# Forget gates and shared rope keys as extra columns of the compressed key product, with buffers on multiples of 512 bytes

### Which function is being tuned?

```python
def odd_mixer(x, w_in, fgate_b, q_norm_w, w_uq, kv_norm_w, w_ukv, w_out):
    proj = x @ w_in                        # (256, 1024) @ (1024, 2344)
    cuts = np.cumsum([512, 512, 512, 8, 512, 256]).tolist()
    qf, kf, vf, fl, cq, ckv, kr = jnp.split(proj, cuts, axis=-1)
    log_f = jax.nn.log_sigmoid(fl.astype(F32) + fgate_b)
    fcum = jnp.cumsum(log_f, axis=1).transpose(0, 2, 1)
    o_fox = block_causal_attention(heads(qf, 8), heads(kf, 8), heads(vf, 8), fcum)
    q = heads(rms_norm(cq, q_norm_w) @ w_uq, 8)          # 64 + 32 rope columns a head
    q = jnp.concatenate([q[..., :64], rope_2(q[..., 64:], pos)], axis=-1)
    kv = heads(rms_norm(ckv, kv_norm_w) @ w_ukv, 8)
    k_rope = jnp.broadcast_to(rope_2(kr[:, None], pos), (b, 8, s, 32))
    k = jnp.concatenate([kv[..., :64], k_rope], axis=-1)
    o_mla = block_causal_attention(q, k, kv[..., 64:], None)
    return jnp.concatenate([o_fox, o_mla], axis=-1) @ w_out
```

### What does the change do?

- The F chunk of gates and rope keys is gone; its 40 columns are appended to the 256 of the compressed key product, which comes in two chunks of 4 k-tiles x 296 columns where it was one of 8 x 256.
- VectorE reads gates and rope keys straight from the banks of that product; ScalarE's copy, TensorE's two transposes and their buffer are gone.
- The steps of the odd mixer stand in another order.
- The fixed buffers and the mixers' area begin on multiples of 512 bytes, and small buffers lie behind the large ones; the identity matrix is used as loaded, without a copy by ScalarE into fp32r.

```diff
     t("cq", "odd_w_in_2", 0, 1544, 512, 8, 4)
-    plan.append(("odd", "F", "odd_w_in_2", 0, [(1536, 8), (2312, 32)], 128, 8, 0))
-    t("ckv", "odd_w_in_2", 0, 2056, 256, 8, 8)
+    for k in (0, 4):
+        plan.append(("ckv", "T", "odd_w_in_2", 0, [(2056, 288), (1536, 8)], 296, 4, k))
...
-for _name, _cols in (("ident", 128), ("gain", 8), ("uo", 256), ("gt", 128), ("mask", 256), ("rope", 128),
-                     ("rope2", 64), ("cnt", 64)):
+for _name, _cols in (("uo", 256), ("gt", 128), ("mask", 256), ("rope", 128), ("rope2", 64), ("cnt", 64),
+                     ("ident", 128), ("gain", 8)):
...
+ALIGN = 512
...
 ODD = """
-@cq fills head f0.0
-@ckv t0.0 t0.1 t1.0 forget t1.1 fkcopy lrms0 fsoft t2.0 t2.1 t3.0 +l +l t3.1 t4.0 t4.1 +h t5.0 t5.1 +h latent0 t6.0
-t6.1 t7.0 latent1 t7.1 lrms1 f1.0 qcopy0 f1.1 fcum fcrows +l f2.0 +h latent2 f2.1 kcopy0
-@vf +l t0.0 t0.1 t1.0 s16 t1.1 t2.0 n16 t2.1 s17 t3.0 t3.1 t4.0 krope +h s18 t4.1 t5.0 n17 n18 t5.1 u16 s19 u17 t6.0
-t6.1 +l +h t7.0 t7.1 n19 vfcopy f3.0 p17 +l u18 f3.1 +l u19 +h qcopy1 kcopy1 f4.0 f4.1 p19 s20 +h n20 s21
-@uq t0.0 n21 +h t1.0 t2.0 s22 t3.0 +l u20 t0.1 queries0 t1.1 +h n22 queries1 t2.1 t3.1 u21 +h
...
+@cq fills head
+@ckv t0.0 t0.1 t1.0 t1.1 t2.0 t2.1 lrms0 t3.0 t3.1 t4.0 t4.1 +h t5.0 +l +h +l t5.1 t6.0 t6.1 forget t7.0 t7.1 latent0
+lrms1 +l +h fcrows f0.0 fsoft latent1 f0.1 f1.0 f1.1 fcum +l
+@vf t0.0 kcopy0 t0.1 qcopy0 latent2 t1.0 t1.1 +h t2.0 s16 s17 t2.1 t3.0 t3.1 n16 s18 s19 krope t4.0 n17 u16 t4.1
+vfcopy t5.0 t5.1 t6.0 t6.1 +l u17 n18 +h t7.0 +l t7.1 n19 f2.0 u18 f2.1 +h +h p17 +l qcopy1 u19 f3.0 f3.1
+@uq kcopy1 t0.0 t1.0 s20 +l p19 +h s21 s22 n20 n21 n22 t2.0 t3.0 queries0 t0.1 u20 t1.1 t2.1 +h t3.1 queries1 u21 +h
...
-    fixed = area_at((nc.sbuf_base + 63) // 64 * 64)
+    fixed = area_at((nc.sbuf_base + ALIGN - 1) // ALIGN * ALIGN)
...
-    vecs = fixed.take([128, NVEC])
-    cs_at = fixed.at
-    cs = fixed.take([128, NCST])
-    identr = area_at(cs_at + 4 * CST["ident"]).take([128, 128], F32R)
-    sm = fixed.take([128, 56])
     grow_at = fixed.at
     grow = fixed.take([128, 1024])
     brow_at = fixed.at
     brow = fixed.take([128, 1024])
+    cs = fixed.take([128, NCST])
+    vecs = fixed.take([128, NVEC])
+    sm = fixed.take([128, 56])
     st = fixed.take([128, 64])
     mhalf = fixed.take([128, 2])
-    mix_base = fixed.at
+    mix_base = (fixed.at + ALIGN - 1) // ALIGN * ALIGN
...
-    ident = identr[:].bitcast(F32)
+    ident = cs[:, CST["ident"]:CST["ident"] + 128]
...
-        return [(0, 256 if stage == "ckv" else 512)] if stage in T_BANK or stage == "z1" else [(0, 512), (512, 1024)]
+        return [(0, 296 if stage == "ckv" else 512)] if stage in T_BANK or stage == "z1" else [(0, 512), (512, 1024)]
...
-        def forget():
-            pe.wait_ge(s_fk, 1)
-            pe.wait_ge(s_xl, xl_at(6, 1, 0))
-            for t in range(2):
-                ins = turn(ps[:, 6, t * 40:t * 40 + 40], fk[:, tok(t)], ident[0:40, 0:40])
-            ins.then_inc(s_fgm, 1)
-
...
                 act.wait_ge(s_t, t_end(("cq", "ckv")[x]))
+                if x:
+                    act.wait_ge(s_fin, 2)
...
-            elif name == "fkcopy":
-                act.wait_ge(s_f, F_AT["odd", 0])
-                copy(fk[:], ps[0:40, f_bank("odd", 0), 0:S]).then_inc(s_fk, 1)
...
-            elif kind == "identity":
-                act.wait_ge(s_id, 16)
-                copy(identr[:], cs[:, CST["ident"]:CST["ident"] + 128]).then_inc(s_ident, 1)
...
             elif name == "forget":
-                v80 = ps[:, 6, 0:80].rearrange("p (t c) -> p t c", t=2)
-                dve.wait_ge(s_fgm, 1)
-                dve.own(nc.vector.tensor_copy(krt, v80[:, :, 8:40]))
-                tt(lf[:].rearrange("p (t c) -> p t c", t=2), v80[:, :, 0:8],
+                dve.wait_ge(s_t, t_end("ckv"))
+                tt(lf[:].rearrange("p (t c) -> p t c", t=2), ps[:, 0:2, 288:296],
                    sm[:, 48:56].unsqueeze(1).to_broadcast([128, 2, 8]), ALU.add).then_inc(s_fin, 1)
+                nc.vector.tensor_copy(krt, ps[:, 0:2, 256:288]).then_inc(s_fin, 1)
```

More of the change, by code:

```diff
@@ L177 @@
 ODD = """
-@cq fills head f0.0
-@ckv t0.0 t0.1 t1.0 forget t1.1 fkcopy lrms0 fsoft t2.0 t2.1 t3.0 +l +l t3.1 t4.0 t4.1 +h t5.0 t5.1 +h latent0 t6.0
-t6.1 t7.0 latent1 t7.1 lrms1 f1.0 qcopy0 f1.1 fcum fcrows +l f2.0 +h latent2 f2.1 kcopy0
-@vf +l t0.0 t0.1 t1.0 s16 t1.1 t2.0 n16 t2.1 s17 t3.0 t3.1 t4.0 krope +h s18 t4.1 t5.0 n17 n18 t5.1 u16 s19 u17 t6.0
-t6.1 +l +h t7.0 t7.1 n19 vfcopy f3.0 p17 +l u18 f3.1 +l u19 +h qcopy1 kcopy1 f4.0 f4.1 p19 s20 +h n20 s21
-@uq t0.0 n21 +h t1.0 t2.0 s22 t3.0 +l u20 t0.1 queries0 t1.1 +h n22 queries1 t2.1 t3.1 u21 +h
[L184 to L187, removed]
+@cq fills head
[4 more added lines that the diff above has]
+@uq kcopy1 t0.0 t1.0 s20 +l p19 +h s21 s22 n20 n21 n22 t2.0 t3.0 queries0 t0.1 u20 t1.1 t2.1 +h t3.1 queries1 u21 +h
+@ukv s23 t0.0 +l u22 t1.0 p21 across0.0 kvs0 t0.1 across0.1 +l t1.1
+@odd_out kvs1 n23 across0.2 t0.0 u23 t0.1 across0.3 t1.0 across1.0 t1.1 +h +l across1.1 s24 s25 across1.3 t2.0
+across1.2 +l n24 s26 n25 p23 n26 u24 +h t2.1 u25 s27 rows7 n27 t3.0 p25 u26 s28 s29 n28 u27 s30 s31 e4 n29 n30 n31 p27
+u28 +l t3.1 u29 g4 u30 p29 u31 g5 e5 p31 +h e6 e7 g6 end
 """
@@ L282, in all_steps @@
 def all_steps():
-    out = [("warmup", WARM_START), ("square", 0), ("square", 1), ("identity",), ("scaled0", 0, 0), ("turn0", 0, 0),
+    out = [("warmup", WARM_START), ("square", 0), ("square", 1), ("scaled0", 0, 0), ("turn0", 0, 0),
            ("scaled0", 1, 0), ("full", 0, 0), ("turn0", 1, 0), ("full", 1, 0), ("scaled0", 0, 1), ("turn0", 0, 1),
@@ L482, in program @@
     km = area.take([128, 2, 768])
-    fk, fc, fc2 = early.take([40, S]), early.take([8, S]), early.take([8, S])
+    fc, fc2 = early.take([8, S]), early.take([8, S])
     vm, vf = area.take([128, 2, 512]), area.take([128, 2, 512])
     qh, kh = area.take([66, 8, S]), area.take([66, 8, S])
+    odd_mem = (area.take([128, 4, 384]), area.take([128, 4, 384]), area.take([128, 4, 8]))
     lf = area.take([128, 16])
     f_soft = [area.take([128, 16]) for _ in range(5)]
-    odd_mem = (area.take([128, 4, 384]), area.take([128, 4, 384]), area.take([128, 4, 8]))
     turned_at = area_at(xt_at)
@@ L506, in program @@
     s_f, s_t = sem("s_f_chunk_done"), sem("s_t_chunk_done")
-    s_ident, s_half = sem("s_identity_made"), sem("s_half_made")
+    s_half = sem("s_half_made")
     s_add, s_sq, s_stats, s_pow = sem("s_residual"), sem("s_squared"), sem("s_stats"), sem("s_rsqrt")
@@ L538, in program @@
     s_lrms, s_latm, s_lath = sem("s_latent_normed"), sem("s_latent_turned"), sem("s_latent_hi")
-    s_lat, s_fk, s_fgm, s_fin = sem("s_latent_lo"), sem("s_forget_copied"), sem("s_forget_turned"), sem("s_forget_in")
+    s_lat, s_fin = sem("s_latent_lo"), sem("s_forget_in")
     s_lf, s_fcm, s_fc = sem("s_forget_logs"), sem("s_forget_sums"), sem("s_forget_scaled")
@@ L609, in f_bank @@
         if stage == "odd":
-            return (5, 3, 2, 3, 2)[n]
+            return (3, 2, 3, 2)[n]
         if n < 2:
@@ L621, in f_bank_free @@
         if stage == "odd":
-            return ((s_xl, xl_at(6, 0, 1)), (s_lrms, 2), (s_lrms, 1), (s_qc, 1), (s_kc, 1))[n]
+            return ((s_lrms, 2), (s_lrms, 1), (s_qc, 1), (s_kc, 1))[n]
         q = int(stage[3])
@@ L911, in turn_rows @@
             else:
-                pe.wait_ge(s_ident, 1)
+                pe.wait_ge(s_id, 16)
             if b == 0:
@@ L1056, in latent @@
             bank = (7, 4, 5)[k]
-            pe.wait_ge(*((s_xl, xl_at(6, 1, 1)), (s_xl, xl_at(6, 0, 0)), (s_fk, 1))[k])
+            pe.wait_ge(*((s_xl, xl_at(6, 1, 1)), (s_xl, xl_at(6, 0, 0)), (s_xl, xl_at(6, 0, 1)))[k])
             pe.wait_ge(s_lrms, 2 if k < 2 else 4)
@@ L1063, in latent @@
             ins.then_inc(s_latm, 1)
-        def forget():
-            pe.wait_ge(s_fk, 1)
-            pe.wait_ge(s_xl, xl_at(6, 1, 0))
-            for t in range(2):
-                ins = turn(ps[:, 6, t * 40:t * 40 + 40], fk[:, tok(t)], ident[0:40, 0:40])
-            ins.then_inc(s_fgm, 1)
         def forget_sums():
             pe.wait_ge(s_lf, 1)
-            pe.wait_ge(s_fin, 1)
+            pe.wait_ge(s_xl, xl_at(6, 1, 0))
             mm(ps[0:8, 6, 0:S], lf[:, 0:8], UO, start=True, stop=False)
@@ L1134, in pe_program @@
                 latent(*k)
-            elif kind == "forget":
-                forget()
             elif kind == "fcum":
@@ L1346, in odd_step @@
                 is_k, m = int(name == "kcopy"), k[0]
-                n = 1 + is_k + 2 * m
+                n = is_k + 2 * m
                 act.wait_ge(s_f, F_AT["odd", n])
@@ L1437, in act_program @@
                 heads_hi(k[0] // 16, k[0] % 16)
-            elif kind in ("lrms", "fkcopy", "latent", "fsoft", "queries", "kvs", "across", "qcopy", "kcopy", "vfcopy"):
+            elif kind in ("lrms", "latent", "fsoft", "queries", "kvs", "across", "qcopy", "kcopy", "vfcopy"):
```

(6 more changed lines are left out.)

### Where does the old version spend its time?

One profiled execution on the slowest core, in us unless ns is written; L12 is line 12 of the kernel. 1 busy time (PEld: TensorE's weight loads), 2 busy tenths in 40 slices (PEclk: granted clock), 3 DMA queues, 4 the chain that ended last, 5 costly groups with the idle time before them and its releaser, 6 DMA issues.

```text
span 1243.1 us, 18247 instructions
## 1 busy us (share of the span) xinstructions
PE 1229.6 (99%) x7551; PEld 1080.4 (87%) x7551; DVE 853.1 (69%) x1165; ACT 623.4 (50%) x780; POOL 63.7 (5%) x84
## 2 busy tenths in 40 slices
PE   9999999999999999999999999999999999999997
PEld 9998999888777999988898888888879977888886
DVE  6756878647776787764676787776467567867644
ACT  6445655434556665543575535444327673644430
POOL 0000000000000000000007400000011001000000
PEclk9999999999999999999999999999999999999999
DMA  9655455554543455554542347555426342755530
GB/s 356 238 193 186 170 179 194 203 173 171 183 148 112 163 204 174 193 199 164 186 161 103 136 176 263 172 201 181 175 102 245 113 170 70 269 183 190 186 119 34
DMA packets 32370, 218.73 MB, mean 176 GB/s; under 512 B 3728, under 2 KB 4000, under 8 KB 7328
## 3 DMA queue, kind: packets, MB, share of 16 engines
q1 hardware_dynamic: 30560, 211.28, 47.7%
q0 software_dynamic: 1728, 6.29, 1.5%
HBM read 216.49 MB, written 1.05 MB: 175 GB/s over the span
## 4 chain that ended last, share of the span: by engine, by line
PE 94%; DVE 2%; ACT 1%; POOL 1%; DMA 1%; issue 0%; SPq 0%; DVEq 0%; POOLq 0%; ACTq 0%
PE ps L902 41%; PE ps L829 11%; PE ps L837 9%; PE ps L838 9%; PE ps L841 9%; PE ps L830 6%; PE ps L831 2%; PE ps L945 1%; PE ps L918 1%; PE ps L955 1%; PE ps L972 1%; POOL t L1937 1%; PE ps L1024 0%; PE ps L877 0%; DVE t L1455 0%; PE ps L1038 0%
## 5 line engine op out<-in xcount | busy, mean ns | idle before, releaser
L902 PE MATMUL ps<-t,t 128*128 128x512 f32 (+2 forms) x2280 | 547.3, 394 | 0.0
L1455 DVE TENSOR_TENSOR t<-t,t 128x2048 fp32r<-128x2048 f32 (+1 forms) x199 | 450.1, 2272 | 121.8 <-PE ps L902 105.4
L902 PEld LDWEIGHTS ps<-t,t 128*128 128x128 f32 x2280 | 416.6, 188 | 90.6 <-issue 1.4
L1154 ACT CAST t<-t 128x2048 fp32r<-128x2048 f32 (+1 forms) x199 | 375.9, 1898 | 228.5 <-PE ps L902 126.2
L837 PE MATMUL ps<-t,t 128*128 128x256 f32 x1008 | 254.7, 285 | 0.0
L838 PE MATMUL ps<-t,t 128*128 128x256 f32 x1008 | 253.6, 284 | 0.0
L829 PE MATMUL ps<-t,t 128*128 128x512 f32 x560 | 201.1, 398 | 0.0
L837 PEld LDWEIGHTS ps<-t,t 128*128 128x128 f32 x1008 | 194.1, 193 | 0.4 <-issue 0.2
L838 PEld LDWEIGHTS ps<-t,t 128*128 128x128 f32 x1008 | 194.2, 193 | 0.2
L830 PE MATMUL ps<-t,t 128*128 128x256 f32 x640 | 166.6, 281 | 0.0
L841 PE MATMUL ps<-t,t 128*128 128x256 f32 x1008 | 162.4, 283 | 0.0
(11 more groups left out here) (209 smaller groups left out, 793.1 us busy)
## 6 DMA issues: line engine op xcount, KB each, us to landing
t<-in_wts SPq DMA_DIRECT2D x195, 1024.0 KB, 4.9
t<-in_rows POOLq DMA_DIRECT2D x12, 512.0 KB, 4.7
t<-in_wts SPq DMA_DIRECT2D x4, 512.0 KB, 5.4
t<-in_wts SPq DMA_DIRECT2D x2, 768.0 KB, 4.6
t<-in_x_in SPq DMA_DIRECT2D x2, 512.0 KB, 4.1
out<-t SPq DMA_DIRECT2D x4, 256.0 KB, 2.1
t<-in_cst SPq DMA_DIRECT2D x1, 448.0 KB, 13.2
t<-in_pw SPq DMA_DIRECT2D x1, 256.0 KB, 2.7
```

The source lines that it names most:

```text
L902: ins = mm(ps[:, t_bank(stage, t, j), 0:c1 - c0], a, w[:, k, c0:c1], start=kt == 0 and part == 0, stop=kt == KTS[stage] - 1 and part == 2)
L1154: copy(wh[:, k, 0:w], wraw[:, r, 0:w]).then_inc(s_hi, 1)
L1455: tt(wl[:, k, 0:w], wraw[:, r, 0:w], wh[:, h, 0:w].bitcast(F32), ALU.subtract).then_inc(s_lo, 1)
```

### How long did it take before?

| | |
|---|---|
| time, median of 3 | 1242.99 us (1242.82 to 1245.94) |
| profiled execution | 1244.43 us, its span 1243.1 us |
| granted TensorE clock | 0.997 |
| PE busy | 1229.6 us (99%), 7551 matmuls |
| DVE busy | 853.1 us (69%) |
| ACT busy | 623.4 us (50%) |
| DMA | 176 GB/s mean |

### Did it help?

The edit saved 1.1% of the run time.

The kernel after takes 1230.41 us (1230.35 to 1230.71), before 1243.05 us: ratio 0.9894, interval 0.9876 to 0.9911. It is faster by 1.1%, almost four times what was forecast. The two profiled spans are 1243.1 and 1229.0 us, 14.1 us apart.

What follows compares the result with a forecast made beforehand. TensorE was taken to bound the kernel everywhere. Removed and added odd-mixer work netted -2.6 us, with 0.8 us of waits counted as removed: in all -3.4 us, giving 1239.6 us, range 1235.0 to 1242.6.

Steps and rivals of the forecast that it cites:

- a term that it set to zero: Whole kernel: alignment of buffers to 512 bytes, taken as neutral because no row showed its cost.
- one pace, 0.230 us: Odd mixer: nine matmuls of 512 columns took 2.07 us, 0.230 each; used to price the 40 added columns.
- 0.5 ns over all 7551 matmuls: All matmuls on the path: 0.5 ns off each would be 3.8 us, the reason the range reaches further down.
- The 24 matmuls of the separate chunk: Odd mixer: removing the narrow chunk of forget gates and rope keys, 24 matmuls of 256 columns, saves 2.88 us.
- The two transposes of the gates: Odd mixer: removed, saving 0.31 us, along with ScalarE's copy that TensorE waited for, 0.26 us on the chain.
- The 40 extra columns: Odd mixer, compressed key product: 48 matmuls grow from 256 to 296 columns, about 0.017 us each, adding 0.83 us.
- the two waits named: Odd mixer: 0.7 us before L1089's transposes and 0.6 us before L945's scores may go; 0.8 of 1.3 us counted.
- The strongest way to the other side: Odd mixer: gates and keys leave PSUM late behind VectorE's splits; two waits of 2 to 3 us give about 1245 us.

### Why was the prediction wrong?

The prediction said 1239.6 us, from 1235.0 to 1242.6, and the kernel took 1230.41. Its direction was right; a term that it set to zero was the largest of all. Of the 13.9 us by which the stretches of the two traces differ, the faster pace of one kind of matmul gives 7.2, the odd mixer 4.05, and a shorter wait with the clock behind it 2.4.

**The main cause: the stationary and the moving operand of the T products now stand at the same place within 512 bytes.** In the down projections the stationary operand lies in the mixers' area, the memory behind the fixed buffers in which each layer keeps its intermediate results, and the moving one in the weight buffers; before they stood 96 and 128 bytes past a multiple of 512, now both at 0. The new placement alone, with the old odd mixer, took 1234.61 us where the kernel before, measured beside it, took 1244.08. Most of that is the pace of the 512-column matmuls in the four down projections: 233.4 ns from one to the next before, 226.6 ns after, 6.7 us over the four, and 0.6 us more in the output product of the first mixer. With the change complete but the mixers' area 32 bytes further on, the pace was back at 233.3 ns and the time at 1237.91 us, 7.5 us more than after. VectorE and ScalarE, which use the same memory, don't make the difference, for the pace is the same with and without them. From start to start in the first three down projections it was 233.4 ns before and 226.7 after where neither of the two was at work (325 and 319 intervals), and 233.5 and 227.7 where they were at work throughout (367 and 394).

**It is not the multiple of 512 as such.** With every buffer 64 bytes past one, the kernel took 1230.52 us at 226.6 ns. With the weights on a multiple of 512 and the mixers' area 128 bytes past one, it took 1237.61 us at 232.4 ns. With the weight buffers alone 160 bytes past one and all else in place, also the products that had run at 227 to 228 ns in every kernel went to 234 ns, and the time to 1241.36 us. So in this kernel a T product of 512 columns is fast when both operands start at the same place within 512 bytes, and in the down projections 6 to 8 ns slower in each of the five other cases tried (differences of 32 bytes in both directions, 64, 128 and 160 bytes). Not every difference is slow: half of the odd mixer's output product stood 192 bytes apart before and ran at 230.6 ns, as it did after at 0; with the weights at 160 it took 233.2. So standing alike was enough in every case seen, but which differences cost, and how the hardware brings that about, is open. The Trainium skill, "SBUF — State Buffer", section "Who interferes with whom", gives TensorE two read ports, one for the moving operand and one for weight loads, and calls them independent. The measured pace depends on the two addresses together (226.6 ns at 0 and 0 and at 64 and 64, 232.4 at 128 and 0), which two reads without any effect on each other would not explain; here the measurement decides.

**The step that failed** is the sentence that took the alignment to 512 bytes as neutral, since no row showed its cost. The trace of the kernel before did show it: the T products of the turned activations went at 228 ns a matmul and those of the down projections at 233.4, with the same columns, no wait in the chain and the granted clock at 1.00 in both. The prediction read one pace, 0.230 us, from a product of the first kind mixed with other work, and never asked why the same matmul had two. It did price 0.5 ns over all 7551 matmuls as a tail, which would be 3.8 us; what came was 6 to 7 ns on 1152 of them, 7.2 us.

**A second gain was missed: the wait for GpSimd and the clock behind it, 2.4 us.** Before, in the state-space mixer, TensorE stood idle for 1.54 us, and over the 6 us behind it the granted clock was 0.70 and 0.73, partly at 1.2 instead of 2.4 GHz. After, it stood for 0.6 us and the clock stayed at 1.00; the wait gave 0.93 us and the clock 1.5. This came with the new placement of the fixed buffers: both traces with the old one have a wait of 1.5 us, all six with the new one 0.6 us, the one with the old odd mixer included. The timeline of GpSimd before (start us, us, engine, line):

```profile
656.63 6.36 POOL L1937 TENSOR_TENSOR t<-t,t 128x512 f32<-128x512 f32 x1 [27.72 <-DVE t L1673]
```

After:

```profile
652.72 1.36 POOL L1923 TENSOR_TENSOR t<-t,t 128x512 f32<-128x512 f32 x1 [27.73 <-DVE t L1659]
```

The same multiplication took 6.36 us before, spanning two 2.3 us splits of VectorE, and 1.36 us after, where VectorE's two splits took 6.18 us instead of 4.49. That looks like one waiting for the other. The Trainium skill, "SBUF — State Buffer", section "Who interferes with whom", says that a VectorE instruction with two SBUF inputs and a GpSimd one that reads SBUF exclude each other for a whole instruction, and that the order of issue decides who waits; the times agree with the first, with 5 us for GpSimd the one time and 1.7 us for VectorE the other. The second the traces can't show: in both, GpSimd's instruction is recorded 0.37 us ahead of the first of the two splits. Why the new placement turns the outcome is open: no run moved the buffers that GpSimd and VectorE use there one at a time. The loss does not seem to be in every execution of the kernel before. Of those measured beside the experiments all but one (2421.43 us) lie in two groups: at 1242.6 to 1243.1 us the mean granted clock was 0.998 or 0.999, at 1244.1 to 1244.7 us it was 0.997, and the profiled one is of the second group. The executions of the kernel after lie within 0.4 us. With the weight buffers moved, one execution of ten shows the same step (1242.99 us at 0.997, the others 1241.0 to 1241.6), so the new placement may not exclude the loss. That would explain why the medians differ by 12.6 us and the spans of the profiled runs by 14.1; no trace of the first group was kept.

**The odd mixer came near its forecast, the waits in part by luck.** The forecast was 3.4 us; the traces give 4.05 us, the times 4.2 (1234.61 us with the new placement and the old odd mixer, against 1230.41). The 24 matmuls of the separate chunk gave 2.87 us (934.17 to 937.04 us in the trace before), where 2.88 was said. The two transposes of the gates took 0.24 us and held TensorE up by 0.4 before them, 0.6 in all, where 0.57 was said. The 40 extra columns cost 0.7 to 0.8 us, since a matmul of 296 columns takes 0.135 us and one of 256 takes 0.120; 0.83 was said. That leaves 1.3 us, where the waits were counted at 0.8. Of the two waits named, the one before the scores (0.6 us) went, but the one before the query transposes only fell from 0.7 to 0.6. Two that were not counted went as well, 0.6 and 0.4 us, and two new ones of 1.3 and 0.2 us came. By these the waits give 0.2 us in all; the other 1.1 lie in delays that are not recorded as idle time of TensorE, since its matmuls overlap, and no run took them apart.

**The strongest way to the other side** was that gates and keys leave PSUM late and hold up what comes behind, by 4 to 6 us. A wait there did appear, but of 1.3 us, before the transposes of the compressed queries and behind VectorE, and the waits that went, 1.7 us, outweighed it.

### What carries over to other kernels?

When a kernel is bound by back-to-back matmuls, compare the pace of equal matmuls between stages, start to start: two paces for one shape, at the same granted clock and with no wait in the chain, are a term to explain, not noise. In this kernel putting the stationary and the moving operand at the same place within 512 bytes, where they had stood 32 bytes apart, was worth 7.5 us of 1238 without one instruction less. A claim that a placement is neutral is worth one cheap run that shifts a single area, and a shift of all buffers together tells a boundary from a difference.

### What did the hardware show that was not expected?

- The pace of a T matmul with 512 columns depends on the difference of its operands' places: in the down projections 226.6 ns at 0, 232.4 to 234.3 ns at 32, 64, 128 and 160 bytes. At 192 bytes, in another product, it showed no cost (230.6 ns against 230.6 at 0). Those of 384 columns showed nothing: with the weights 160 bytes off they had a mean of 340 ns, 339 after. The 560 wide F matmuls went the other way, 199.6 us busy with the weights 160 bytes off and 201.0 us after. So no difference was faster than 0 for the T products, but that is no rule for every product.
- A wait of TensorE of 1.54 us was followed by about 1.5 us of loss through the lower clock; a wait of 0.6 us at the same place was followed by none. There the wait cost twice its length. But a wait of 1.3 us in the odd mixer of the kernel after was followed by none either, the clock staying at 1.00, so the length of a wait alone doesn't tell.
